# Another order of tiles in the last quarter of a two-layer decoder, and half of the last scalings on GpSimd

## What was changed

In the last quarter the order becomes up 0, 1, 2; down 0, 1, 2; up SMP, up 3; down SMP, down 3. The loops over the normalisations follow the new order. Of the last tile (3), chunks 1, 3, 5 and 7 are scaled by GpSimd. The result is written in the new order, and the second half of tile 3 in two writes of two chunks.

```diff
@@ -81,14 +81,17 @@
-    woven("up13", "dn13", 1)
+    for name, t in (("up13", 0), ("up13", 1), ("up13", 2), ("dn13", 0), ("dn13", 1), ("dn13", 2), ("up13", SMP), ("up13", 3),
+                    ("dn13", SMP), ("dn13", 3)):
+        tile(name, t)
...
-LN_TILES = [(ln, t) for ln in range(4) for t in range(5)]
+WOVEN_GROUPS = [g for g in LIN if g[0] in WOVEN_UP]
 LN_NAME = {v: k for k, v in LN_OF.items()}
+LN_TILES = sorted([(ln, t) for ln in range(4) for t in range(5)], key=lambda a: POS[LN_NAME[a[0]], a[1], 0])
...
+    def by_pool(ln, t, c):
+
+        return (ln, t) == (3, 3) and c % 2 == 1
...
-                    act.wait_ge(*s_n.got(ln, t, c))
+                    act.wait_ge(*(s_np if by_pool(ln, t, c) else s_n).got(ln, t, c))
...
-                elif m < 2 and t < SMP or t == SMP:
-                    act.wait_ge(*s_hqa.got(name, t - 1, 6 + m))
                 else:
-                    act.wait_ge(*s_hqa.got(name, t, m - 2))
+                    act.wait_ge(*s_hqa.got(*WOVEN_GROUPS[WOVEN_GROUPS.index((name, t, m)) - 2]))
...
-                    act.wait_ge(*s_stat.got(ln, 3, 5))
+                    act.wait_ge(*s_stat.got(ln, 2 if ln == 3 else 3, 5))
...
-                for c in [c for c in range(NCH) if ln_last(ln, t) + lag_of(ln, c) + 1 == i]:
+                for c in [c for c in range(NCH) if ln_last(ln, t) + lag_of(ln, c) + 1 == i and not by_pool(ln, t, c)]:
...
+            for c in (1, 3, 5, 7):
+                if ln_last(3, 3) + lag_of(3, c) + 1 == i:
+                    if c == 1:
+                        pool.wait_ge(*s_rstd.got(3, 3))
+                    pool.wait_ge(*s_d.got(3, 3, c))
+                    pool.tensor_tensor(out=xf[3][:, c, :], in0=xf[3][:, c, :], in1=rst[(5 * 3 + 3) % 2][:, :],
+                                       op=ALU.mult).then_inc(*s_np.tick(3, 3, c))
...
+                    elif ln == 3 and t == 3:
+                        pool.wait_ge(*s_stat.got(ln, SMP, 7))
...
+        for t in (0, 1, 2, SMP, 3):
+            if t == SMP:
+                sp.wait_ge(*s_n.got(3, SMP, 3))
+                sp.dma_start(out=yt[:, 16384:16896], in_=xf_all[:, 16384:16896]).then_inc(*s_yd[SMP].tick(by=16))
+                continue
+            for first, last in ((0, 3), (4, 7)) if t < 3 else ((0, 3), (4, 5), (6, 7)):
+                sp.wait_ge(*s_y.got(t, last))
+                lo, hi = t * 4096 + first * 512, t * 4096 + (last + 1) * 512
+                sp.dma_start(out=yt[:, lo:hi], in_=xf_all[:, lo:hi]).then_inc(*s_yd[t].tick(last, by=16))
```

More of the change, by code:

```diff
@@ L276, in emit @@
     s_stat, s_msq, s_var, s_lnl, s_rstd = sig("s_stat"), sig("s_msq"), sig("s_var"), sig("s_lnl"), sig("s_rstd")
-    s_d, s_n, s_lxb, s_y = sig("s_d"), sig("s_n"), sig("s_lxb"), sig("s_y")
+    s_d, s_n, s_np, s_lxb, s_y = sig("s_d"), sig("s_n"), sig("s_np"), sig("s_lxb"), sig("s_y")
     s_cg, s_u, s_hal, s_tl, s_a2, s_a1, s_a0, s_cy = (sig("s_cg"), sig("s_u"), sig("s_hal"), sig("s_tl"), sig("s_a2"),
@@ L1325, in sp_program @@
         sp.dma_start(out=cpt[:, :], in_=tails[0][:, :, :].rearrange("p c r -> p (c r)")).then_inc(*s_cpd.tick(by=16))
-        for t in range(4):
[L1327 to L1335, removed]
+        for t in (0, 1, 2, SMP, 3):
[7 more added lines that the diff above has]
+                sp.dma_start(out=yt[:, lo:hi], in_=xf_all[:, lo:hi]).then_inc(*s_yd[t].tick(last, by=16))
+        for t in range(4):
+            sp.wait_ge(*s_yd[t].got(7))
         sp.wait_ge(*s_yd[SMP].got())
```

## What the kernel has to compute

```python
def layer_norm(x, g, b):
    xf = x.astype(jnp.float32)
    mu = jnp.mean(xf, axis=-1, keepdims=True)
    var = jnp.mean(jnp.square(xf - mu), axis=-1, keepdims=True)
    return ((xf - mu) * lax.rsqrt(var + LN_EPS) * g.astype(jnp.float32) + b.astype(jnp.float32)).astype(x.dtype)
...
def mlp(x, w_up, w_down):
    return jnp.square(jax.nn.relu(x @ w_up)) @ w_down
...
    for i in range(DEPTH):
...
        x = layer_norm(ALPHA * x + h, ln1_g[i], ln1_b[i])
        x = layer_norm(ALPHA * x + mlp(x, mlp_w_up[i], mlp_w_down[i]), ln2_g[i], ln2_b[i])
```

## The kernel as it stood

| what | value |
|---|---|
| median of 3 runs | 1609.78 us (1608.66 to 1610.08) |
| profiled execution, its own time | 1610.14 us |
| its span, slowest core (7) | 1609.1 us |
| other cores | 1603.7 to 1606.8 us |
| TensorE busy, share of the span | 94% |
| VectorE, ScalarE, GpSimd | 49%, 40%, 16% |
| granted clock of TensorE, 1560 to 1584 us / 1584 to 1610 us | 1.00 / 0.50 |
| TensorE busy, 1560 to 1584 us / 1584 to 1610 us | 21.84 of 24 us / 1.67 of 26 us |
| scaling of a chunk (L1077), 128 of them, mean | 0.851 us |
| write of 1 MB of the result, median to landing | 3.9 us |
| write of 512 KB (gp), to landing | 2.8 us |

### Its profile

One profiled execution on the slowest core, in us unless ns is written; L12 is line 12 of the kernel. 1 busy time (PEld: TensorE's weight loads), 2 busy tenths in 40 slices (PEclk: granted clock), 3 DMA queues, 4 the chain that ended last, 5 costly groups with the idle time before them and its releaser, 6 DMA issues.

```text
span 1609.1 us, 25308 instructions; the slowest of 8 cores (1603.7 to 1609.1 us)
## 1 busy us (share of the span) xinstructions
PE 1519.9 (94%) x8592; PEld 721.6 (45%) x8592; DVE 792.4 (49%) x1237; ACT 645.5 (40%) x1072; POOL 260.1 (16%) x266
## 2 busy tenths in 40 slices
PE   4899988998999999999999999998999999999993
PEld 1345544443444444444444345443444444444441
DVE  2465655569424443342367755669334433431547
ACT  2356674136930301303675322247811301304665
POOL 1100111456000000000244000064000000000342
PEclk9999999999999999999999999999999999999996
DMA  9323014896331232033006000090333033000012
GB/s 141 61 79 53 1 53 165 239 246 104 53 53 17 37 53 46 8 53 53 1 1 106 1 1 5 4 157 1 53 53 52 2 53 53 1 1 1 27 79 112
DMA packets 36030, 91.74 MB, mean 57 GB/s; under 512 B 2976, under 2 KB 5664, under 8 KB 33856
## 3 DMA queue, kind: packets, MB, share of 16 engines
q0 software_dynamic: 27760, 54.69, 21.3%
q1 hardware_dynamic: 8144, 35.43, 6.1%
HBM read 127.10 MB, written 17.70 MB: 90 GB/s over the span
## 4 chain that ended last, share of the span: by engine, by line
PE 84%; DVE 4%; issue 4%; ACT 3%; DMA 2%; POOL 1%; DVEq 0%; ACTq 0%; POOLq 0%
PE pb L551 67%; PE pb L403 4%; PE pb L467 3%; DMA ring<-gla_w_in 2%; PE pb L393 2%; PE pb L556 2%; PE pb L509 2%; DVE xf L1068 1%; PE pb L605 1%; PE pb L603 1%; ACT xb L775 1%; DVE xf L1077 1%; PE pb L363 0%; PE pb L516 0%; PE pb L366 0%
## 5 line engine op out<-in xcount | busy, mean ns | idle before, releaser
L551 PE MATMUL pb<-xb,ring 128*128 128x512 bf16 x2816 | 615.3, 380 | 4.8 <-DVE hq L1141 4.5
L551 PE MATMUL pb<-hq,ring 128*128 128x512 bf16 x2560 | 562.8, 379 | 0.0
L551 PEld LDWEIGHTS pb<-xb,ring 128*128 128x128 bf16 x2816 | 274.8, 98 | 335.7 <-issue 9.0
L551 PEld LDWEIGHTS pb<-hq,ring 128*128 128x128 bf16 x2560 | 249.5, 98 | 298.0 <-issue 0.3
L1108 DVE TENSOR_TENSOR xf<-xf,pb 128x512 f32<-128x512 f32 x198 | 135.7, 686 | 237.0 <-PE pb L551 232.2
L814 ACT ACTIVATE sqt<-pb 128x512 f32<-128x512 f32 x132 | 78.9, 598 | 376.5 <-PE pb L551 368.9
L1094 DVE SCALAR_TENSOR_TENSOR hq<-pb,sqt 128x512 bf16<-128x512 f32 x132 | 91.3, 692 | 140.2 <-ACT sqt L814 140.2
L1235 POOL TENSOR_TENSOR xb<-xf 128x512 bf16<-128x512 f32 x64 | 85.0, 1328 | 326.1 <-DVE xf L1108 262.3
L1112 DVE SCALAR_TENSOR_TENSOR xf<-xf,prx,pb 128x512 f32<-128x512 f32 x96 | 71.4, 745 | 132.6 <-PE pb L551 132.6
L803 ACT ACTIVATE sqt<-pb 128x512 f32<-128x512 f32 x132 | 77.3, 586 | 137.8 <-PE pb L551 136.4
L1077 DVE TENSOR_TENSOR xf<-xf,rst 128x512 f32<-128x512 f32 x128 | 108.5, 851 | 1.6 <-ACT rst L765 1.6
(11 more groups left out here) (185 smaller groups left out, 1116.7 us busy)
## 6 DMA issues: line engine op xcount, KB each, us to landing
ring<-mlp_w_up POOLq DMA_DIRECT2D x8, 2048.0 KB, 17.1
ring<-mlp_w_down POOLq DMA_DIRECT2D x8, 2048.0 KB, 16.0
S<-sg SPq DMA_DIRECT2D x16, 512.0 KB, 6.8
xf<-xt SPq DMA_DIRECT2D x4, 2048.0 KB, 14.6
gs<-S SPq DMA_DIRECT2D x16, 512.0 KB, 9.5
yt<-xf SPq DMA_DIRECT2D x8, 1024.0 KB, 3.9
ring<-conv_w_in POOLq DMA_DIRECT2D x3, 2048.0 KB, 15.5
xb<-xt POOLq DMA_DIRECT2D x4, 1024.0 KB, 12.2
```

The source lines that it names most:

```text
L551: ins = pe.matmul(pb[b][:, :], lhsT=wts(name)[:, c, m * 128:(m + 1) * 128], rhs=src[:, c, :], start=(c == 0), stop=(c == NCH - 1))
```

## Timing with the edit

The edit hardly moved the run time (+0.23%).

The changed kernel takes 1612.13 us (median; lowest 1611.18) against 1608.31 us of the kernel before (lowest 1607.68), measured side by side: ratio 1.0023, 95% interval 1.0015 to 1.0031, so about 3.7 us slower. Four of the 17 runs of the changed kernel and one of the 17 before fell in a slow state, in which one half of the chip shows a lower clock; the ratio compares the others. The span of its profiled execution is 1610.9 us on the slowest core (3) against 1609.1 us before (core 7); the two cores did not start the last quarter at the same moment. From the first matmul of `up13` to the end of the span it is 1610.9 - 1458.98 = 151.9 us after and 1609.1 - 1460.44 = 148.7 us before: 3.3 us more. In the mean of the eight cores it is 152.1 against 148.6 us, 3.5 us more.

A forecast was written before the change was run, and what follows sets the result against it. TensorE was taken to bound the last quarter until 1580 us, VectorE the end after that; 11.1 us of waits and clock loss less 7.8 us in the tail gave 3.3 us more, 1613.1 us, range 1604 to 1618 us.

The forecast's parts named there:

- the tail: End of the kernel, set by VectorE: less normalisation work, a wait removed and a smaller final write save 7.8 us.
- Wait for ScalarE before down 3: Before the last tile's down projection, TensorE waits for ScalarE's last square of up 3, by count 5.8 us.
- Half clock after it: After TensorE idles before down 3, the engine may lose its clock, an estimated cost of 2 us.
- Waits for statistics in the row of three down tiles: From chunk 12 of 24 VectorE falls behind at 2.2 us a chunk; TensorE waits an estimated 3.3 us.
- The scalings on GpSimd: At the end of the kernel, four of tile 3's eight scalings leave VectorE, saving 4 x 0.68 = 2.7 us.
- The wait of the first scaling: At the end of the kernel, the wait for the samples' variance before tile 3's scaling goes, about 1 us.
- The samples' four operations: At the end of the kernel, the samples' normalisation on VectorE is taken out, saving 3.1 us.
- the smaller last write: At the end of the kernel, the final write is half as large, saving an estimated 1 us.

## Afterwards

### Why the prediction was right

The forecast was 1613.1 us, 3.3 us more than the kernel before: 11.1 us more ahead of the tail, for two kinds of waits of TensorE and a loss of its clock, less 7.8 us in the tail, the stretch after the variance of the last tile. Measured were 1612.13 us against 1608.31 us, 3.7 us more by the ratio of 1.0023. The costs and gains that were forecast are the ones that the runs show. That the count of the longest wait came so near, and that two wrong terms of the tail cancelled, was in part luck.

The main cause of the loss is the time that TensorE stands still before the down projection of the last tile (down 3), waiting for ScalarE to finish the squares of its up projection (up 3), and the half clock behind it: 5.2 us and 1.6 us, which is most of the 11 us that the new order costs ahead of the tail. ScalarE is late because output scalings of tiles 1 and 2 (gain and bias) now fall between these squares. With seven of these scalings cut to 16 of 512 columns, and nothing else changed, the wait fell to 2.2 us, the clock stayed up, and the kernel took 0.9991 of the time before instead of 1.0023 (interval 0.9981 to 1.0001); with the same scalings in full but moved behind the wait it fell to 0.2 us or less, and the kernel took 0.9994 (0.9984 to 1.0005). So either edit makes up for the loss; that the kernel is then faster than before is not shown.

Point by point:

- **Wait for ScalarE before down 3, forecast 5.8 us: 5.2 us.** The forecast was a count of ScalarE's steps: in up 3 each chunk has output scaling, relu and square (1.92 us measured, 1.90 forecast) against 1.73 us on TensorE, behind a variance chain (ScalarE, VectorE, ScalarE: the standard deviation of tile 2) that must come first, and no chunks without scaling to catch up in. That is what the trace shows, but 5.8 does not follow from the terms named: 3.2 us from the start of TensorE's next matmuls to the relu, six steps of 1.90 and 1.3 us to the last square, less six chunks of 1.75 and the samples' down of 2.0 on TensorE, give 3.4 us. The 3.2 us were 4.6 (1555.05 to 1559.69): ScalarE began the variance chain 0.75 us later than in up 2 of the old order, from which the 3.2 were read, still busy with the square of the chunk before, and did one output scaling ahead of the relu. So the steps were rightly seen and the nearness of the sum was partly luck. In the old order down 2 and the samples' up stood between up 3 and down 3 and hid this; in the new one only the samples' down does, 1.9 us.
- **Half clock after it, forecast 2 us: 1.6 us.** Twenty-four matmuls took 6.94 us behind the wait, at a granted clock of 0.52 at first, and 5.34 us where the wait was 2.2 us and the clock stayed at 1.00. The two levels are 1.2 and 2.4 GHz; these are the two states of the table in the Trainium skill ("TensorE: Matmul & The Clock Gate", section "What's actually happening"), and the matmuls' distance agrees: 0.43 us against 0.216.
- **Waits for statistics in the row of three down tiles, forecast 3.3 us: 2.4 us** (2.1 and 0.3). VectorE needed 2.2 us a chunk, as forecast, by turns 2.56 and 1.85; why TensorE waited 0.9 us less than was estimated from that is not shown. With the scaling of tiles 0 and 1 cut to 16 columns VectorE kept up, these waits fell to 0.2 us, and the kernel took 1.0007 of the time before; but the wait for ScalarE stayed at 4.8 us. So the crowding of VectorE is a cost of its own and not the root of the larger one.
- **The tail, forecast 7.8 us shorter: 8.0 us**, from the end of tile 3's variance chain to the end of the span 12.7 us (1598.23 to 1610.9) instead of 20.7 (1588.44 to 1609.1). Two of its terms were mis-sized and happened to cancel, which is luck. The scalings on GpSimd were put at 2.7 us and gave 1.4: with all of them back on VectorE the tail was that much longer. GpSimd needs 1.59 us for one beside VectorE's and 0.33 us for the hand-over, so that a pair of chunks takes 1.92 us instead of 2 x 1.26. The wait of the first scaling was put at 1 us and gave 2.8: before, not only the samples' variance but also the last scaling of tile 2 (1589.50) and two subtractions of the mean (1590.10) stood ahead of tile 3's first scaling (1591.41, 3.0 us after its variance was ready); after, it starts in 0.2 us. The samples' four operations gave 3.1 us as forecast, the smaller last write 0.8 instead of 1.0 (4.0 us from the last scaling to the end instead of 4.8).
- **Not in the forecast:** the samples' normalisation now lies in down 3, where it takes VectorE 4.5 us (1583.15 to 1587.65) instead of 3.1, since two of its operations run against GpSimd's; TensorE waited 0.6 us for the samples' bank. VectorE's adds of down 3 come in a bunch behind it, so that ScalarE's last two squares wait 1.8 us for GpSimd, which is still summing the pair before, and the variance is ready 0.6 us later after the last add than in the old order. The delay of the last add itself, 10.7 us, is 0.9 us more than the waits ahead of it (5.2, 2.4 and 0.6 us) and the clock (1.6) make up: the samples' down and statistics (1.9 and 0.5 us) now stand ahead of the last chunk on TensorE, while the last add follows its matmuls 1.7 us sooner, VectorE being no longer behind there. The last 0.2 us stay open.

In the sum: the last add of down 3 begins 10.7 us later (131.05 us after the first matmul of the quarter instead of 120.37), the variance chain takes 0.6 us more, the tail 8.0 us less. That is 3.3 us by the traces, 3.3 by the forecast and 3.7 by the ratio. The rows are, in the changed kernel, the last add, the last two squares and the end of the variance chain,

```profile
1590.03 0.69 DVE L1113 TENSOR_TENSOR xf<-xf,pb 128x512 f32<-128x512 f32 x1 [0.58 <-PE pb L558]
...
1591.58 1.33 ACT L833 ACTIVATE zsqf<-xf,prx 128x512 f32<-128x512 f32 x2 [1.84 <-POOL zsq L1258]
...
1597.60 0.63 ACT L772 ACTIVATE rst<-rst 128x512 f32<-128x512 f32 x1
```

and in the kernel before the last add, the end of the chain and the first scaling of tile 3:

```profile
1580.81 0.68 DVE L1108 TENSOR_TENSOR xf<-xf,pb 128x512 f32<-128x512 f32 x1
...
1587.81 0.63 ACT L765 ACTIVATE rst<-rst 128x512 f32<-128x512 f32 x1
...
1591.41 0.69 DVE L1077 TENSOR_TENSOR xf<-xf,rst 128x512 f32<-128x512 f32 x1
```

That VectorE's steps in the down tiles alternate between 2.56 and 1.85 us comes from GpSimd: the scaling, with both inputs in SBUF, took 1.38 us where GpSimd's addition had begun 0.4 us before it, ending some 0.5 us after that addition (1534.59 against 1534.05), and 0.68 us where GpSimd was idle. GpSimd's next addition, begun at 1534.01 beside this scaling, took 1.72 us instead of 1.27. The subtraction of the mean, with one input in PSUM, took 0.74 us beside the first addition. The Trainium skill ("SBUF — State Buffer", section "SBUF: two separate sides") says that an instruction of VectorE with two SBUF inputs and one of GpSimd that reads SBUF lock each other out for its whole length; this trace agrees.

### What to carry to other kernels

When tiles are put in a new order to shorten the tail, count for each engine the work per step in the new neighbourhood and not only over the whole: here ScalarE was busy for 40% of the span and still was late by 5 us, because the work of three tiles met in one stretch. Look at which stages of the old order gave another engine time to catch up (down 2 between up 3 and down 3) before taking them out. A wait of TensorE should be priced with the clock that it may lose, and work whose result only a store waits for can be emitted behind the critical stretch: that alone turned 1.0023 into 0.9994 here, the time before within its interval.

### What the runs showed of the hardware that was not expected

- How much a wait costs in clock varied with little difference in the wait: after 5.2 us of idling 24 matmuls took 6.94 us in the changed kernel; with VectorE's scalings of tiles 0 and 1 cut to 16 columns they took 6.6 to 8.3 us on six cores of one run, each after about 4.8 us of idling; with ScalarE's seven output scalings cut they took 5.34 us after 2.2 to 2.3 us, with no loss. What decides between 6.6 and 8.3 us is not shown.
- An output scaling of ScalarE took 0.80 us for 512 columns and still 0.38 us for 16: cutting the columns to a thirty-second saved only half of the time.
